# Waits as a condition of the instruction behind them, in a two-layer hybrid decoder trunk

## What was changed

One constant is turned over. With it set, the helper class keeps back the last wait ahead of an instruction and puts it on that instruction as its own condition; where several waits stand ahead of one instruction, all but the last stay instructions. This holds for all engines and for transfers.

```diff
-ATTACH = False
+ATTACH = True
```

## The computation

```python
h = rmsnorm(x, g_pre[l]) * (1.0 + scale[:, None]) + shift[:, None]
proj = h @ w_in[l]                       # 2048 -> 10368 columns
u_a, z_a, shifted, gate_a, gate_b = jnp.split(proj, split_in, axis=-1)
...
y_a = y_a * pool_scale[l] * jax.nn.silu(z_a)          # pooling branch
...
o = wkv7(rh, dh, kh, vh, -kk, kk * ah)                # state recurrence over the tokens
...
merged = (jax.nn.sigmoid(gate_a) * (y_a @ w_br_a[l])
          + jax.nn.sigmoid(gate_b) * (y_b @ w_br_b[l]))
out = merged @ w_out[l]
x = x + gate[:, None] * rmsnorm(out, g_post[l])
```

## The kernel as it stood

| what | before |
|---|---|
| time, median of 3 runs | 5431.45 us (5415.07 to 5676.92) |
| profiled execution, its own time | 5422.34 us |
| its span, slowest core | 5420.8 us |
| spans of the 8 cores | 5369.0 to 5420.8 us |
| TensorE (PE) busy, share of the span | 4013.4 us, 74% |
| VectorE (DVE) busy | 2702.3 us, 50% |
| ScalarE (ACT) busy | 1556.6 us, 29% |
| GpSimd (POOL) busy | 756.9 us, 14% |
| chain that ended last: PE, DVE, issue | 56%, 16%, 12% |

### Its profile

How to read it: one execution, slowest core, us unless ns; L and a number is a source line. 1 busy time by engine, 2 the same in 40 slices (tenths; PEclk the granted TensorE clock), 3 DMA queues, 4 the chain that set the end, 5 groups by cost and what they waited for, 6 DMA issues and landing times.

```text
span 5420.8 us, 101481 instructions; the slowest of 8 cores (5369.0 to 5420.8 us)
## 1 busy us (share of the span) xinstructions
PE 4013.4 (74%) x36901; PEld 2005.6 (37%) x37524; DVE 2702.3 (50%) x6113; ACT 1556.6 (29%) x3244; POOL 756.9 (14%) x1029
## 2 busy tenths in 40 slices
PE   2688878877877777775888776666777777777578
PEld 2344434433434443342334333333333333333233
DVE  3466666544444454441546645555554554555244
ACT  2333333323333333320003333332333333333101
POOL 1210101121221212111000021010110101100010
PEclk8799989988988988886999988787887888888699
DMA  9631313354444535435563253131331323321384
GB/s 208 84 43 25 39 24 37 46 64 49 55 59 53 68 42 66 52 50 101 130 127 125 101 60 40 25 35 22 38 42 24 41 30 43 42 30 22 62 155 143
DMA packets 634343, 339.13 MB, mean 63 GB/s; under 512 B 491616, under 2 KB 616832, under 8 KB 625408
## 3 DMA queue, kind: packets, MB, share of 16 engines
q0 software_dynamic: 532752, 170.85, 30.1%
q1 hardware_dynamic: 101104, 161.74, 9.6%
HBM read 431.96 MB, written 71.32 MB: 93 GB/s over the span
## 4 chain that ended last, share of the span: by engine, by line
PE 56%; DVE 16%; issue 12%; ACT 6%; DMA 6%; SPq 2%; POOL 1%; DVEq 1%; another core or an unknown queue 1%; ACTq 0%; POOLq 0%
PE pb L135 38%; DVE big L161 9%; PE pF L135 6%; ACT big L146 6%; PE pBU L135 5%; DVE big L152 4%; PE pFC L135 3%; DMA big<-w_in 3%; PE pBY L135 2%; SPq L182 2%; DMA big<-sgT 1%; DMA big<-w_ada 1%; PE pFC L138 1%; POOL big L182 1%; DVEq L121 1%
## 5 line engine op out<-in xcount | busy, mean ns | idle before, releaser
L135 PE MATMUL pb<-big 128*128 128x512 bf16 (+4 forms) x10094 | 2614.8, 407 | 396.0 <-DMA big<-w_in 153.4
L135 PEld LDWEIGHTS pb<-big 128*128 128x128 bf16 (+2 forms) x10656 | 1006.9, 105 | 1563.3 <-issue 729.9
L182 POOL DMA_DIRECT2D big<-w_in x648 | 482.5, 771 | 3304.0 <-PE pb L135 3303.1
L135 PE MATMUL pBU<-big 64*64 64x64 bf16 (+2 forms) x2560 | 369.6, 225 | 572.7 <-DVE big L161 491.1
L135 PE MATMUL pF<-big 64*64 64x64 bf16 (+2 forms) x11214 | 565.4, 231 | 17.1 <-DVE big L152 9.9
L146 ACT ACTIVATE big<-pb 128x512 f32<-128x512 f32 (+1 forms) x456 | 220.8, 484 | 1229.6 <-PE pb L135 1216.7
L135 PEld LDWEIGHTS pBU<-big 64*64 64x64 bf16 (+2 forms) x2560 | 187.6, 105 | 1011.2 <-issue 969.0
L152 DVE TENSOR_TENSOR big<-big 128x512 bf16<-128x512 f32 (+9 forms) x800 | 464.9, 581 | 140.4 <-ACT big L146 93.1
L146 ACT ACTIVATE big<-big 128x512 bf16<-128x512 f32 (+5 forms) x536 | 322.5, 632 | 694.0 <-DVE big L152 295.6
L146 ACT ACTIVATE big<-pFC 128x512 bf16<-128x512 f32 (+1 forms) x655 | 375.5, 594 | 253.6 <-PE pF L135 173.1
L146 ACT ACTIVATE big<-pb,dcs 128x512 f32<-128x512 f32 x393 | 262.7, 685 | 646.1 <-PE pb L135 646.1
(11 more groups left out here) (121 smaller groups left out, 2657.4 us busy)
## 6 DMA issues: line engine op xcount, KB each, us to landing
big<-w_in POOLq DMA_DIRECT2D x648, 128.0 KB, 4.5
big<-x SPq DMA_DIRECT2D x32, 1024.0 KB, 8.4
big<-w_ada POOLq DMA_DIRECT2D x256, 128.0 KB, 5.0
sgT<-big SPq DMA_DIRECT2D x192, 128.0 KB, 1.9
big<-sgT SPq DMA_DIRECT2D x192, 128.0 KB, 3.6
big<-w_ada POOLq DMA_DIRECT2D x32, 512.0 KB, 43.2
big<-w_out POOLq DMA_DIRECT2D x32, 512.0 KB, 19.8
xmid<-big SPq DMA_DIRECT2D x16, 1024.0 KB, 4.8
```

Source lines behind the costliest of these rows:

```text
L135: return self._on(self.e.matmul(out, lhsT, rhs, start=start, stop=stop))
L182: return self._on(self.e.dma_start(out=out, in_=in_))
```

## On the chip

The edit saved 4.6% of the run time.

The changed kernel takes 5183.94 us (median of 4 runs, 5153.65 to 5218.19). The ratio to the kernel before is 0.954, with a 95% interval of 0.9395 to 0.9685. Some executions of both kernels are some per cent longer, with the cores of one die at a lower granted clock; the ratios leave them out, which is why some medians and ranges do not fit their ratios, and where the profile caught such an execution only the cores of the other die are shown.

What follows compares the result with a forecast made beforehand. TensorE, busy for 74% of the span, was taken to bound the kernel. Savings of 61 us in the recurrence's rounds and 30 us at other late waits made 91 us, giving 5340 us, range 5230 to 5460 us.

Steps and rivals of the forecast that it cites:

- the mechanism: Engine queues: the change pays only where a wait ends late, 0.07 us each, and adds or moves no work.
- The price of a late wait: As its own instruction: 0.02 us in VectorE's queue plus 0.05 us of issue behind it, 0.07 us together.
- TensorE's start behind VectorE: In the chain of waits: TensorE starts 0.14 us after its last input; a hop saves 0.07 us.
- a wait already met is passed for nothing: In the engines' queues: a met wait is passed while the engine still works on the instruction before it.
- the sum: Recurrence rounds 292 x 3 x 0.07 = 61 us, plus 30 us for other late waits: 91 us, 1.7%.
- the term for the other waits: Line 152's 41 waits, small normalisation steps, stage ends and weight refills: about half as much again, 30 us.
- The rival: TensorE: a matmul's own wait stops weight-load overlap; 143 us, about 5480 or 5575 us; slower by over 2% has 0.11.

## Afterwards

### Why the prediction was too small

The forecast was 91 us less, 5340 us, with 5230 us as the lower end of its range. The changed kernel took 5183.94 us, and the profiled span fell by 269 us. The direction and the mechanism were right, the size was not: a change of at most 2% had been given the best chance, 0.49, and faster by more than 2% had 0.40.

The main cause of the measured outcome: a wait that ends late costs about 0.07 us less as a condition of the instruction behind it, and the largest part of the gain came from VectorE's waits for its own last result. With nothing changed but those 3055 waits the kernel took 5299.5 us instead of 5420.8 us in the profile, 121 of the 269 us; with all of VectorE's waits changed, 5260.0 us, 161 us. TensorE's waits alone gave 49 us, those of the other three engines 33 us, which cannot be told from nothing.

- **The price of a late wait, 0.07 us, was right.** Small dependent vector steps stood idle for 0.108 us each before and for 0.034 us after, so 0.074 us went. TensorE's start behind VectorE was undervalued: it fell from 0.14 to 0.05 us, by 0.09 us. The Trainium skill, Perfetto Trace Analysis, section Per-engine timelines, describes an engine's instruction as decoded and put into a wait queue before its condition is met, while behind an instruction that the sequencer handles alone the next is decoded only once that one is done. The 0.034 us beside 0.108 us agree with that.
- **That a wait already met is passed for nothing was right**, and was shown: with a met wait put back ahead of every instruction that carries a condition, and so 102094 instructions, the kernel took 5156.7 us, as against 5152.1 us with 89688. It holds only where the met wait is not itself behind a late one: put directly ahead of the instruction, behind its other waits, it cost 67 us.
- **The step that failed is the sum: all three of its terms were too small.** The prediction counted 292 rounds of the recurrence in which TensorE stood still for VectorE, with three hops each (from one engine's result to the start that needs it), 61 us. It put all other late waits at 30 us, and the matmuls themselves at no change. On core 1, all of whose matmuls are recorded in both profiles, these are TensorE's waits for VectorE in the rounds (L161) and behind line 152 (us in total, times, longest us), before:

```profile
PE pBU L135 <- DVE big L161: 490.3, 292, 6.0
PE pBU L135 <- DVE big L152: 116.5, 41, 6.0
```

and after:

```profile
PE pBU L135 <- DVE big L161: 404.3, 286, 5.1
PE pBU L135 <- DVE big L152: 69.6, 41, 4.9
```

The span of this core fell by 264 us (5388.5 to 5124.7), and TensorE's busy time by 101 us (4103.1 to 4001.8), so TensorE stood still for 163 us less: 86 us in the rounds and 77 us elsewhere. The terms of 61 us, 30 us and nothing thus came to 86, 77 and 101 us.

- **Why the term for the other waits was too small:** VectorE has long chains of small steps, each of which waits for the one before it. The 41 waits behind line 152 end after such a chain, the normalisation of a block. Each fell by 1.14 us (46.9 / 41), about 15 late waits of 0.074 us, and these 41 waits alone gave more than the 30 us put down for everything else; with only VectorE's waits for itself changed they fell from 116.5 to 79.4 us. Counted over core 1, 2187 of VectorE's instructions stood idle for 0.09 to 0.13 us before, 230.6 us together; after, 2196 stood idle for 0.02 to 0.06 us, 76.1 us together, and with only VectorE's waits for itself changed it was 2172 and 75.4 us. So about 2150 of the 3055 waits ended late (2187 less the 39 that still stood idle as long as before), and some 155 us of VectorE's idle time went; what the kernel gained from them depends on who was behind VectorE there. The output stage of layer 0, where VectorE's small steps follow each other, fell from 309 to 278 us, and to 291 us with VectorE's waits for itself alone.
- **The term left out: TensorE's clock.** The same 37524 matmuls took 2.5% less time (4103.1 to 4001.8 us; the profile models their ends), and the granted clock of that core rose from 0.864 to 0.887 on average, by 2.7%, between its two levels of 1.2 and 2.4 GHz (0.50 and 1.00). With only VectorE's waits for itself changed, the core had 0.882 and 4037.6 us of busy time, 66 us of the 134 us that it gained. As the mean of eight cores the clock was 0.868 before, 0.873 with only the other three engines' waits changed, 0.874 with TensorE's, 0.879 with VectorE's (0.880 with those for itself alone) and 0.887 with all, so by and large it rose as the time fell. The Trainium skill, TensorE: Matmul & The Clock Gate, Part 1, says that the default state is throttled and that activity releases it. That the clock rises as standstills shrink agrees with it, but no run here held the clock fixed, so that link is argued, not shown.
- **The rival fell.** It was that a condition on the matmul would keep its weight load from overlapping the matmul before it, at 5480 to 5575 us. With the conditions on TensorE alone the kernel took 5371.8 us, less than before, and behind VectorE's result the weight load starts with its matmul instead of 0.03 us ahead.

The lines that the split of the sum and the clock's item rest on: core 1 over a window that holds the whole execution (length, then busy time of PE, PEld, DVE, ACT, POOL, and PEclk, DMA share, GB/s), before:

```profile
0.00:5500.00 5500.00, 4103.11 (x37524) 2002.64 (x37524) 2701.93 (x6113) 1556.31 (x3244) 755.87 (x1029) 0.87 0.39 62
```

and after:

```profile
0.00:5500.00 5500.00, 4001.79 (x37524) 1956.09 (x37524) 2687.89 (x6113) 1556.82 (x3244) 756.72 (x1029) 0.89 0.40 62
```

ScalarE's busy time is alike and VectorE's 14 us less; TensorE's is 101 us less. What stays open: whether the clock rose because of the shorter standstills; and the gains from VectorE's waits alone, TensorE's alone and those of the other engines sum to 243 of 269 us, and whether the other 26 us need all parts together, or lie within the scatter of single profiles, was not tried.

### What to carry to other kernels

Where engines meet through semaphores, put the wait that is likely to end last on the instruction itself, and leave as instructions of their own those that are met earlier: 11800 met waits cost nothing here, and some of them behind late ones cost 67 us. Count such waits by engine, and above all an engine's waits for its own last result, of which about 2150 of 3055 ended late here. Price them by the idle time between dependent steps in the trace, times all of those steps that lie on an engine others wait for, not only by the row in which the busiest engine waits longest: a chain of a dozen such steps ahead of one of its waits counts a dozen times. And allow for the busiest engine's own work: here its matmuls took 101 us less in the kernel in which it stood still less.

### What the runs showed of the hardware that was not expected

A wait instruction takes its engine's queue a different time on each engine. The wait instructions left in the changed kernel, by engine (count: ns min/median/max, first and last start us):

```profile
L116 DVEq EVENT_SEMAPHORE  x2309: 21/21/21, 3.3 to 5143.0; - x193
L116 PEldq EVENT_SEMAPHORE  x1089: 51/51/51, 9.4 to 5026.6; - x182
L116 ACTq EVENT_SEMAPHORE  x738: 17/17/17, 9.3 to 5139.4; - x185
```

It is 51 ns in TensorE's queue, 21 in VectorE's and 17 in ScalarE's, in line with what a start behind a late result gained in a round of the recurrence: 0.09 to 0.10 us on TensorE and 0.05 to 0.07 us on the others. In spite of that the cheaper wait was worth three times as much: 161 us with VectorE's waits alone as conditions, 49 us with TensorE's. The likely reason is that VectorE waits late more often: some 2150 of its steps stood idle behind a late wait for itself alone.
